# Memory attention: the softmax denominator computed tokens-on-partitions, inverted as 128x4 and spread by two small DMAs

## The diff under test

TensorE computes the denominator with `Eb` as the stationary operand and one column of twos as the moving one: token 4p+q lands on partition p, column q, in eight matmuls of one column each. VectorE inverts this 128x4 tile from PSUM into `rdc`. SyncE stores it to DRAM (128 rows of 16 bytes), waits for that, and loads it back as a row of 512 values broadcast to 128 partitions in `rd`. VectorE multiplies each output by the gate, in place in `sgM`, and GpSimd multiplies that by `rd` into `yM`, at a place in its order that is at least 5.0 units of the plan behind the denominator.

```diff
 def den_at(p, h):
-    z = [behind(PLAN.end(("mm", p, h, "den")) + 0.15)]
-    for q in range(4):
-        z.append(next_free(z[-1] + 0.1))
-    return z
+    return behind(PLAN.end(("mm", p, h, "den")) + 0.15)
...
# TensorE
         elif x == "den":
             E.wait_ge(S["act_mm"], (p, h, "s1"))
-            for mt in range(2):
-                ins = mm(o[:, :], K.twob[:], K.Eb[:, mt, :], mt == 0, mt == 1)
+            for q in range(4):
+                for mt in range(2):
+                    ins = mm(o[:, q:q + 1], K.Eb[:, mt, :].rearrange("m (p q) -> m q p", q=4)[:, q, :], K.twob[:, 0:1], mt == 0, mt == 1)
...
# VectorE
         elif x == "den":
-            yield den_at(p, h)[0]
+            yield den_at(p, h)
             E.wait_ge(S["pe_mm"], (p, h, x))
-            if h == 0 and p == 0:
-                for a in range(2):
-                    E.wait_ge(S[f"okv{a}"], 6 + a)
-            cp(K.rd[:, :], o[:, :]).then_inc(up((p, h, "sum")), 1)
-            read(key, "dve_mm", (p, h, "sum"))
-            for q in range(4):
-                yield den_at(p, h)[1 + q]
-                E.wait_ge(S["dve_mm"], (p, h, "sum"))
-                ins = E.rcp(K.rd[:, 128 * q:128 * q + 128], K.rd[:, 128 * q:128 * q + 128])
-            ins.then_inc(up((p, h, x)), 1)
+            if K.mo[p, h] > 0:
+                E.wait_ge(S["rdo"], K.mo[p, h] - 1)
+            E.rcp(K.rdc[:, :], o[:, 0:4]).then_inc(up((p, h, x)), 1)
+            read(key, "dve_mm", (p, h, x))
         elif x[0] == "o":
-            yield max(behind(z + 0.15), den_at(p, h)[4] + 0.02)
+            yield behind(z + 0.15)
             E.wait_ge(S["pe_mm"], (p, h, x))
-            E.wait_ge(S["dve_mm"], (p, h, "den"))
-            if x == "o1":
-                E.wait_ge(S["pool_mm"], (p, h, "o0"))
-            elif h > 0:
-                E.wait_ge(S["pool_mm"], (p, h - 1, "o1"))
-            tt(K.On[:, :], o[:, :], K.rd[:, :], ALU.mult).then_inc(up((p, h, x)), 1)
+            E.wait_ge(S["dve_mm"], (p, h, "g" + x[1]))
+            sg = K.sgM[int(x[1])][:, :]
+            tt(sg, o[:, :], sg, ALU.mult).then_inc(up((p, h, x)), 1)
             read(key, "dve_mm", (p, h, x))
...
# GpSimd
-        yield max(behind(PLAN.end(key) + 0.15), den_at(p, h)[4]) + 0.45
+        yield max(behind(PLAN.end(key) + 0.15) + 0.45, den_at(p, h) + 5.0)
         dv = int(x[1])
         E.wait_ge(S["dve_mm"], (p, h, x))
-        E.wait_ge(S["dve_mm"], (p, h, "g" + x[1]))
-        tt(K.yM[:, 2 * h + dv, :], K.On[:, :], K.sgM[dv][:, :], ALU.mult).then_inc(S["pool_mm"].up((p, h, x)), 1)
+        E.wait_ge(S["rdi"], K.mo[p, h])
+        tt(K.yM[:, 2 * h + dv, :], K.sgM[dv][:, :], K.rd[:, :], ALU.mult).then_inc(S["pool_mm"].up((p, h, x)), 1)
...
# SyncE
+    def den(p, h):
+        m = K.mo[p, h]
+        yield den_at(p, h) + 0.3
+        E.wait_ge(S["dve_mm"], (p, h, "den"))
+        dma(K.rdd[m % 2], K.rdc[:, :]).then_inc(S["rdo"].up(m, 16), 16)
+        yield den_at(p, h) + 0.35
+        E.wait_ge(S["rdo"], m)
+        if h > 0:
+            E.wait_ge(S["pool_mm"], (p, h - 1, "o1"))
+        elif p > 0:
+            E.wait_ge(S["pe_out"], ("S", 0, 1) if p - 1 == PS else (p - 1, 3, 1))
+        else:
+            E.wait_ge(S["okv0"], 6)
+            E.wait_ge(S["okv1"], 7)
+        dma(K.rd[:, :], K.rdd[m % 2].rearrange("p q -> (p q)").unsqueeze(0).to_broadcast([128, 512])).then_inc(S["rdi"].up(m, 16), 16)
```

More of the change, by code:

```diff
@@ L136 @@
         + [f"xt{q}" for q in range(NX)] + [f"oy{q}" for q in range(NX)] + [f"w{s}" for s in range(NS)]
-        + [f"okv{q}" for q in range(2)] + [f"kb{q}" for q in range(2)] + [f"vb{q}" for q in range(2)])
+        + ["rdo", "rdi"] + [f"okv{q}" for q in range(2)] + [f"kb{q}" for q in range(2)] + [f"vb{q}" for q in range(2)])
 class Sig:
@@ L2342, in sp_program @@
     streams += [y_store(key) for key in PLAN.xuse if key[0] == "out"]
-    streams += [kv_store(q) for q in range(8)] + [states(j) for j in range(8)] + [final()]
+    streams += [kv_store(q) for q in range(8)] + [den(p, h) for p in range(NP) for h in range(4)] + [states(j) for j in range(8)] + [final()]
     in_order(streams)
@@ L2389, in emit @@
     K.wkvs = dout("wkvs", (NB, 16, 64, 64))
+    K.rdd = nc.dram_tensor("rdd", [2, 128, 4], F32).ap()
     with ExitStack() as es:
@@ L2445, in emit @@
         K.rd, K.On = dt[:, 3074:3586], dt[:, 3586:4098]
+        K.rdc = sb("rdc", (128, 4))
         K.sgM = [dt[:, 4098:4610], dt[:, 4610:5122]]
@@ L2516, in emit @@
         K.cvo, K.cvi = seen, {c: t for t, c in enumerate(seen)}
+        K.mo = {(p, h): 4 * p + h for p in range(NP) for h in range(4)}
         K.mgo = [key[1:4] for key in PLAN.order if key[0] == "mg" and key[4] == "g" or key[0] == "mgS" and key[2] == "g"]
```

## The program it belongs to

```python
def _mem_attention(q, mem_k, mem_v):          # 4 heads of 256, 256 memory tokens
    b, t, _ = q.shape
    qh = q.reshape(b, t, MEM_HEADS, MEM_HEAD_DIM).astype(jnp.float32)
    s = jnp.einsum('bthd,bmhd->bhtm', qh, mem_k.astype(jnp.float32)) * (MEM_HEAD_DIM ** -0.5)
    pr = jax.nn.softmax(s, axis=-1)
    o = jnp.einsum('bhtm,bmhd->bthd', pr, mem_v.astype(jnp.float32))
    return o.reshape(b, t, D_MEM)

# in _layer
y_mem = _mem_attention(q_mem, mem_k, mem_v).astype(x.dtype) * jax.nn.silu(g_mem)
merged = (jax.nn.sigmoid(m_conv) * (y_conv @ w_branch[0])
          + jax.nn.sigmoid(m_rwkv) * (y_rwkv @ w_branch[1])
          + jax.nn.sigmoid(m_mem) * (y_mem @ w_branch[2]))
```

## Where the time went without the edit

| | |
|---|---|
| time, median of 2 runs | 2423.47 us (2418.21 to 2428.72) |
| profiled execution, its own time | 2418.7 us |
| its span, slowest core (all cores) | 2417.6 us (2400.5 to 2417.6) |
| PE busy | 2031.8 us, 84% |
| PEld busy | 1146.4 us, 47% |
| DVE busy | 1447.8 us, 60% |
| ACT busy | 1236.2 us, 51% |
| POOL busy | 826.5 us, 34% |
| chain that ended last, by engine | PE 61%, DVE 17%, ACT 12%, issue 6%, DMA 2%, POOL 1% |
| DMA, mean over the span | 87 GB/s |

### Profiler output for the unedited kernel

One profiled execution on the slowest core, in us unless ns is written; L12 is line 12 of the kernel. 1 busy time (PEld: TensorE's weight loads), 2 busy tenths in 40 slices (PEclk: granted clock), 3 DMA queues, 4 the chain that ended last, 5 costly groups with the idle time before them and its releaser, 6 DMA issues.

```text
span 2417.6 us, 56027 instructions; the slowest of 8 cores (2400.5 to 2417.6 us)
## 1 busy us (share of the span) xinstructions
PE 2031.8 (84%) x21611; PEld 1146.4 (47%) x21611; DVE 1447.8 (60%) x3550; ACT 1236.2 (51%) x3109; POOL 826.5 (34%) x1534
## 2 busy tenths in 40 slices
PE   3888788787999978888999788777779999888898
PEld 2464444565544534444545444354445555544344
DVE  2565566556556566667666757666556555666633
ACT  2455455676655545555445544355545555555312
POOL 1332233442333323333443333332323333233332
PEclk9999799787899979999999989966659999899999
DMA  7358233892355374444656644422123443444485
GB/s 157 54 96 163 68 60 54 137 151 39 62 89 89 62 149 71 72 71 70 123 89 114 131 70 78 73 45 36 27 67 58 83 77 71 105 80 71 79 161 120
DMA packets 94828, 209.79 MB, mean 87 GB/s; under 512 B 40521, under 2 KB 42722, under 8 KB 94534
## 3 DMA queue, kind: packets, MB, share of 16 engines
q0 software_dynamic: 49744, 165.96, 41.2%
q1 hardware_dynamic: 44822, 40.26, 6.1%
HBM read 356.30 MB, written 15.82 MB: 154 GB/s over the span
## 4 chain that ended last, share of the span: by engine, by line
PE 61%; DVE 17%; ACT 12%; issue 6%; DMA 2%; POOL 1%; DVEq 0%; ACTq 0%; SPq 0%; POOLq 0%
PE ps L185 57%; PE ps L188 4%; ACT L191 3%; DVE s_dense L208 2%; ACT s_dense L191 2%; DVE s_M L201 2%; ACT s_XZY L194 1%; DVE s_xt L208 1%; DVE s_XZY L205 1%; DVE s_R L205 1%; DVE s_dense L217 1%; ACT s_xnb L191 1%; DVE s_SBK L205 1%; ACT s_rn L191 1%; DVE s_dense L205 1%
## 5 line engine op out<-in xcount | busy, mean ns | idle before, releaser
L185 PE MATMUL ps<-s_xnT,s_ring 128*128 128x512 bf16 (+1 forms) x4384 | 947.1, 355 | 50.5 <-DVE s_dense L208 26.4
L185 PEld LDWEIGHTS ps<-s_xnT,s_ring 128*128 128x128 bf16 x4384 | 401.4, 104 | 300.6 <-issue 76.3
L224 POOL DMA_DIRECT2D s_ring<-wall x284 | 164.1, 579 | 669.3 <-PE ps L185 645.1
L194 ACT CAST s_XZY<-ps 128x256 bf16<-128x256 f32 (+2 forms) x816 | 257.3, 336 | 242.2 <-PE ps L185 238.8
L191 ACT ACT_TABLE_LOAD x153 | 196.3, 1283 | 179.8 <-PE ps L185 151.9
L205 DVE TENSOR_TENSOR s_XZY<-ps,s_XZY 128x128 bf16<-128x128 f32 (+1 forms) x672 | 175.6, 284 | 125.6 <-ACT s_XZY L194 92.7
L185 PE MATMUL ps<-s_XZY 64*64 64x64 bf16 (+1 forms) x4704 | 185.2, 210 | 56.2 <-DVE s_XZY L205 43.0
L191 ACT ACTIVATE s_dense<-ps 128x512 f32<-128x512 f32 (+1 forms) x208 | 120.4, 582 | 210.4 <-PE ps L185 209.6
L185 PEld LDWEIGHTS ps<-s_XZY 64*64 64x64 bf16 x4704 | 131.2, 111 | 178.2 <-DVE s_XZY L205 130.7
L208 DVE SCALAR_TENSOR_TENSOR s_dense<-s_dense,ps 128x512 f32<-128x512 f32 (+2 forms) x176 | 116.4, 661 | 164.1 <-PE ps L185 88.4
L214 DVE CAST s_U<-ps 64x128 bf16<-64x128 f32 x272 | 76.6, 283 | 116.7 <-PE ps L185 114.2
(11 more groups left out here) (248 smaller groups left out, 4348.7 us busy)
## 6 DMA issues: line engine op xcount, KB each, us to landing
s_ring<-wall POOLq DMA_DIRECT2D x284, 512.0 KB, 6.0
s_xt<-xall SPq DMA_DIRECT2D x34, 512.0 KB, 8.1
y<-s_xt SPq DMA_DIRECT2D x17, 512.0 KB, 3.2
s_R<-ck POOLq DMA_DIRECT2D x16, 512.0 KB, 8.6
s_R<-cv POOLq DMA_DIRECT2D x8, 512.0 KB, 9.5
s_dense<-cv POOLq DMA_DIRECT2D x8, 512.0 KB, 10.0
s_R<-swkv SPq DMA_DIRECT2D x16, 256.0 KB, 6.2
wkvs<-s_R SPq DMA_DIRECT2D x16, 256.0 KB, 4.9
```

Source lines behind the costliest of these rows:

```text
L185: return self.put(self.e.matmul(out, lhsT, rhs, start=start, stop=stop))
L194: return self.put(self.e.copy(out=out, in_=in_))
L224: return self.e.dma_start(out=out, in_=in_)
```

## Measured

The kernel now needs 0.76% less time.

The changed kernel takes 2404.28 us (median) against 2419.22 us for the kernel before, runs of both taken together. The ratio is 0.9924 with a 95% interval of 0.9904 to 0.9944, so about 18 us are gained (0.0076 x 2419), 14 to 23 us by the interval; the two medians are 15 us apart.

A forecast was written before the change was run, and what follows sets the result against it. The prediction took TensorE, alternating with VectorE, to bound the memory attention. VectorE's 30 us less 8 us given back less 4 us for TensorE's matmuls made 18 us off 2423: 2405 us, range 2380 to 2428 us.

The forecast's parts named there:

- What bounds, and how much of VectorE's work counts: Memory attention: TensorE carries the chain, alternating with VectorE; removing reciprocals gains 24 us, copies 6 us, 8 us given back.
- TensorE's form: Each head's denominator: eight matmuls at 0.17 us replace two of 0.38 us, costing some 4 us on the chain.
- The transfers: Small store and load per head: 3.2 us each, 6.4 us together, mostly landed before GpSimd needs them.
- The way to the slower side: Second transfer lands some 3 us late per head; GpSimd, in order, delays its weight loads: 48 us cost, 2453 us.

## Review

### Why the prediction was right

The main cause of the gain is the time that VectorE no longer spends on the copy and the four reciprocals of each head. With that work put back into the changed kernel, at its old places and with no output product waiting for its result, the ratio to the kernel before went from 0.9924 to 1.0003, so it is worth about 19 us (13 to 26 by the intervals). What the relief acts through is known in part: TensorE's waits for VectorE's products fell from 16.0 to 9.4 us on core 7 and were 15.8 us again with the work put back. That is at most 6.6 of the 19 us. Through which other instructions behind the reciprocals the rest came, no run says.

- **What bounds, and how much of VectorE's work counts.** The prediction read from the chain that about 24 of 60 us of reciprocals and 6 us of copies lie on it, and gave 8 us back to what ends next: 22 us net. On the chain of core 7 they were 21.8 and 4.4 us, and the net worth was 19 us by the work put back. Busy time would have misled: the copies and reciprocals are 71 us by their durations, and about a quarter of that reached the end.
- **TensorE's form.** It was priced at 4 us, from the durations of single matmuls. This step failed: the matmuls overlap, and a head's eight one-column ones took 0.41 us together where the two of 512 columns took 0.60 us. With the eight alone put into the kernel before, the ratio was 1.0001 (0.9985 to 1.0016), +0.2 us, and 4 us lies at the very edge of the interval.
- **The transfers.** This step failed too: at 3.2 us each, the time of a 512 KB store, they would mostly be landed before GpSimd asks. On the slowest core the store took 4.5 us and the broadcast load 5.6 us in the median, 10.1 us together where 6.4 were estimated. The time that they had also shrank, 9.7 us between the copy and the first product in the kernel before, since VectorE reached the product earlier: in one head on core 7 it started 10.6 us behind the start of the denominator's first matmul before, and 8.3 us after. GpSimd stood waiting for the landing in 11 of 16 heads on core 7, 45.5 us in all, and in 5 heads, 15.7 us, on core 0. The conclusion drawn from the step, that this costs next to nothing, was not contradicted nevertheless: without the transfers the ratio was 0.9923, where it is 0.9924 with them, though the intervals would hide up to 8 us. What explains it is not in the prediction. Without the transfers GpSimd waited 41.9 us for VectorE's product on both cores, with them 48.3 us on core 0 and 61.2 us on core 7 for product and landing together, so the one wait in good part took the place of the other.
- **The way to the slower side.** The prediction named it as a landing that comes too late and holds GpSimd. It did not happen with one way over DRAM, and no run made the landing only a few us later. With the store and the load done twice in each head, GpSimd waited 212.8 us for landings in 16 heads in place of 28.4 in 7 (core 4), and the kernel was 4.6% slower than the one before. The carrier was not the weight loads alone, as the prediction had it: in one head the profile shows TensorE idle for 13.95 us until a GpSimd addition of the recurrence that stood behind the late product.

That the sum of 18 us met the measured 18 so closely is partly luck: the size taken too large for TensorE (4 us against 0.2) and the slightly generous one for VectorE (22 against 19) offset each other, and neither difference is clear of the noise of these runs. The same holds for the level: 2405 us was counted from 2423 us, the median of two executions, where ten gave 2419 us.

The Trainium skill, page "DMA: Bandwidth & Descriptors", section "Rules for kernel authors", says that transfers under 64 KB pay mostly overhead, and that one should issue a DMA early and wait for it late. This case's trace agrees: the store of 2 KB took 4.5 us in the median, and those of 512 KB to the output took 3.9 us in the same kernel; the doubled way showed what it costs when the wait is not late enough. The same page's section on the anatomy of a DMA that GpSimd issues states a fixed cost of about 2.0 us; these two, issued by SyncE among the weight loads, took 4.5 and 5.6 us in the median, above twice that, though the store took 1.4 us at best. What stretches them was not isolated here.

### What to carry to other kernels

Price work taken off an engine that alternates with the bottleneck by its pieces on the chain of waits, not by its busy time: of 71 us here 26 were on the chain and about 19 reached the end. Where an engine issues in order, work that nobody waits for still costs the same, and a wait costs whatever stands behind it: look at the next instruction of that engine and who needs it. That taking a latency away moves nothing is no proof of slack, since it may only uncover another wait of much the same length; lengthen it once, and the cliff shows. And work put back at its old places in an in-order engine delays again all that stood behind it: it shows what the work is worth, not which of the delayed instructions mattered.

### What the runs showed of the hardware

- A reciprocal on VectorE costs far more for each column than a copy: 0.944 us for 128 columns and 0.173 us for 4, that is 6.2 ns for each further column ((944 - 173) / 124; the first read SBUF, the second PSUM), where the copy of 512 columns out of PSUM took 0.68 us in all.
- A store of 16 bytes from each of 128 partitions, 2 KB in all, took 1.4 to 8.5 us to land, 4.5 in the median, and the load that broadcasts these 2 KB to 256 KB took 5.6 us, among the weight loads of 512 KB that took 6.4 us.
- The one-column matmuls' weight loads, which read `Eb` with a stride of four elements, took 0.119 us, against 0.098 us for the 128x128 loads in the sample part with the same tile of twos as the moving operand. Whether the stride makes the difference, no run isolated.
- Eight matmuls of one column on 128x128 weights, each with a load of its own, took 0.41 us from the first start to the last end, though each is recorded with 0.17 us; two of 512 columns took 0.60 us with 0.38 us each.
